# Turning the own jobs by transposes and summing their two halves on VectorE

## The chip, the cores and the metric

The kernel runs on the 8 cores of one Trainium2 chip. All eight run the same program at the same time; a core reads all weights, works on its own slice of the tokens and writes its own outputs. There is no exchange between cores. The metric is the device time of the slowest core, in microseconds (us). Of each core the engines TensorE (PE, with its weight loads as PEld), VectorE (DVE), ScalarE (ACT) and GpSimd (POOL) run their own instruction streams side by side, and SyncE (SP) issues the transfers of the weights.

## The reference

One layer of an encoder, for 256 prompt tokens and 64 sample tokens, width 2048, in float32. Cut to what matters here (left out: the three branches mLSTM, sparse attention and cross attention, and the causal convolution of width 3):

```python
def mixer(x, pos, past, mstate, mem_k, mem_v, topk, g_mix, w_in, b_ig, b_fg, w_branch, w_out):
    xn = rmsnorm(x, g_mix)
    (mq, mk, mv, mo, mi, mf, aq, ak, av, iq, ik, iw, cq, gt) = split_in(xn @ w_in)
    ...
    branches = jnp.stack([branch_a, branch_b, branch_c], axis=2)
    proj = jnp.einsum('btnc,ncd->btnd', branches, w_branch)
    gates = jax.nn.sigmoid(gt.reshape(B, T, N_BRANCH, D_MODEL))
    merged = jnp.sum(gates * proj, axis=2)
    return merged @ w_out, (k_new, v_new, ki_new), new_mstate

def conv_ffn(x, conv_prev, g_ffn, w_up, conv_w, conv_b, w_down):
    u = rmsnorm(x, g_ffn) @ w_up
    ...
    return (jax.nn.silu(gate) * val) @ w_down, ext[:, -(CONV_W - 1):]
```

Each core computes all keys, values and states, but queries, gates, branches and the feed-forward part for its own tokens alone: 40, with 4 more ahead of them for the convolution, R = 44 in all.

## The kernel before

**Units.** The weights come as 588 units, mostly 128 x 1024 floats (512 KB). SP issues each unit's transfer into a ring of raw slots (10 at first, 20 from unit 264 on, later 24); a slot is free again when TensorE has used its unit (`w_used`). ScalarE casts the unit to its high part `w_hi` (a ring of 5), VectorE subtracts and writes the low part `w_lo` over the raw slot. ScalarE's and VectorE's `split(t + 4)` stands at the start of their slot `t`, while TensorE multiplies unit `t` in its slot `t`. The activations are split into high and low parts too.

**Jobs.** A job is a block of 512 output columns. A job of kind own (33 in the first phase: cq, iq, aq, g, mq, mo and br0 to br2; later out, up, down) has the 44 high and 44 low token columns as its stationary side, so its bank holds 88 rows x 512: the products of the high and of the low activations, which have yet to be added. Own jobs of 8 units (br0 to br2: 4 units) are mixed with ctx jobs, whose units have four times the matmuls. mem_k and mem_v are of the first 56 units.

**After an own job.** Four steps, each put by `schedule()` into a slot counted from the job's last unit:

- `evict` (slot last): ScalarE copies the bank to `out_tokens`, in the code `gs[:, j.n % 2, :]`, 88 x 512, two buffers. For aq and iq GpSimd rotates it (`rope_own`).
- `turn` (last + 2; + 4 for aq and iq, + 3 for br0 to br2): TensorE multiplies four column blocks of `out_tokens` (stationary, 88 x 128) with `II` (88 x 44, two unit matrices one over the other), which turns the block and adds its halves at once. The four results, 128 x 44 each, stand in the bank `TB`. Each of these float32 matmuls makes two records in the trace.
- `take` (same slot as the turn): ScalarE reads `TB`, with a copy to `cqT`, `aqT`, `qT`, `iqd` or with tanh to `gate_tanh`, `o_tanh`. For br0 to br2 VectorE takes, multiplying with the gate and summing into `merged`.
- The next turn waits for `t_read`, which the take counts up.

Slots set the order on every engine; nothing is moved at run time. Because an engine's stream is in order, a take that waits for its turn holds back the casts behind it. Steps of attention, scans and selections stand in the same slots: `select` runs ten rounds of MAX and MATCH_REPLACE on VectorE, one in three slots, and `k_turn` turns keys on TensorE with `turn_`, a plain transpose against the identity `ident`.

## Time and profile before

| | us |
|---|---|
| median of 3 runs | 1062.87 (1062.62 to 1065.49) |
| the profiled execution | 1059.73 |
| its span on the slowest core (core 1) | 1057.9 |
| spans of the eight cores | 1050.7 to 1057.9 |
| TensorE busy | 923.0 (87%) |
| VectorE busy | 854.5 (81%) |
| ScalarE busy | 740.9 (70%) |
| bytes moved | 321.65 MB, 304 GB/s on average |

The profiled execution took 1059.73 us, of which 1057.9 are the span from first to last instruction; it is 3.1 us under the median of the timed runs. A busy share over the whole span mixes stages: the first phase (units 0 to 323, up to about 637 us) holds the own jobs in question, and the second (up and down) follows. So the profile is read by stretches: which engine the chain of waits runs through there, how full the others are, and at which rate the weights come. Times of matmuls overlap, so the distance of two starts tells more than a duration.

### The profile page before, as it was taken

To read this page: it belongs to the slowest core of one execution; us is meant where nothing else is said; L and a number is where in the kernel's file an instruction comes from. 1 tells how busy PE (TensorE), PEld (TensorE's weight loads), DVE (VectorE), ACT (ScalarE), POOL (GpSimd) and SP (SyncE) were. 2 spreads that over 40 slices of the span, in tenths; PEclk is the share of its full clock that TensorE was granted. 3 is DMA by queue.
4 is the path that set the end of the run, shared out by engine and by line. 5 is a ranking of instruction groups with operands and counts; after the bars stand their busy time and mean duration, and the time that the engine had idled before them with its cause. 6 is when DMAs were issued, how large, how long until landed. Compare 5 with 4: busy or idle time off the path is not lost.

```text
span 1057.9 us, 12689 instructions; the slowest of 8 cores (1050.7 to 1057.9 us)
## 1 busy us (share of the span) xinstructions
PE 923.0 (87%) x4371; PEld 641.4 (61%) x4371; DVE 854.5 (81%) x1107; ACT 740.9 (70%) x976; POOL 51.9 (5%) x80
## 2 busy tenths in 40 slices
PE   5989988999999999999999887887877788777876
PEld 5967656886757776777775654544444444443443
DVE  4968876669998776577879979988888898987876
ACT  5547775777657675467768768887878877866674
POOL 0200013250000000200000000000000000000000
PEclk9989998999999998799999988899889988999998
DMA  8999898987987888489999999999999999999994
GB/s 262 321 313 293 275 281 252 322 254 272 305 310 275 277 294 283 139 291 328 337 326 338 329 338 330 333 325 323 342 322 346 327 329 337 327 339 327 338 328 173
DMA packets 88951, 321.65 MB, mean 304 GB/s; under 512 B 10388, under 2 KB 10592, under 8 KB 88376
## 3 DMA queue, kind: packets, MB, share of 16 engines
q1 hardware_dynamic: 86488, 312.69, 89.7%
q0 software_dynamic: 2400, 8.16, 2.3%
q8 instruction: 35, 0.57, 0.2%
q14 instruction: 28, 0.23, 0.1%
HBM read 316.39 MB, written 4.42 MB: 303 GB/s over the span
## 4 chain that ended last, share of the span: by engine, by line
PE 45%; DMA 24%; DVE 21%; ACT 6%; issue 3%; SPq 0%; ACTq 0%; DVEq 0%
PE bank L553 44%; DMA w_raw<-in_w 18%; DVE w_lo L1156 11%; DMA w_raw_more<-in_w 4%; ACT w_hi L901 3%; DVE w_lo_more L1156 2%; DMA w_raw_late<-in_w 1%; ACT conv L1006 1%; PE bank L556 1%; DVE conv L1317 1%; DVE score L1411 1%; DVE conv L1311 1%; DMA mem_raw<-in_memT 1%; DVE top L1409 1%; DVE score L1399 0%
## 5 line engine op out<-in xcount | busy, mean ns | idle before, releaser
L1156 DVE TENSOR_TENSOR w_lo<-w_raw,w_hi 128x1024 fp32r<-128x1024 f32 (+1 forms) x449 | 532.8, 1221 | 129.9 <-ACT w_hi L901 126.2
L901 ACT CAST w_hi<-w_raw 128x1024 fp32r<-128x1024 f32 (+1 forms) x449 | 455.1, 1042 | 140.5 <-DMA w_raw<-in_w 71.0
L553 PE MATMUL bank<-w_hi,h_parts 128*88 128x512 f32 x352 | 156.3, 444 | 54.4 <-DVE w_lo L1156 25.0
L553 PE MATMUL bank<-w_hi,x_own_parts 128*88 128x512 f32 x336 | 137.9, 411 | 6.1 <-DVE mem_kT L1254 4.7
L553 PE MATMUL bank<-w_lo,x_own_parts 128*88 128x512 f32 x336 | 134.1, 399 | 0.0
L553 PEld LDWEIGHTS bank<-w_hi,h_parts 128*88 128x88 f32 x352 | 59.0, 167 | 115.5 <-DVE w_lo L1156 43.1
L1156 DVE TENSOR_TENSOR w_lo_more<-w_raw_more,w_hi 128x1024 fp32r<-128x1024 f32 x83 | 99.5, 1222 | 19.2 <-ACT w_hi L901 18.3
L901 ACT CAST w_hi<-w_raw_more 128x1024 fp32r<-128x1024 f32 x83 | 85.4, 1047 | 24.5 <-DMA w_raw_more<-in_w 23.2
L553 PE MATMUL bank<-w_hi,y_parts 128*84 128x512 f32 x176 | 77.2, 439 | 24.6 <-DVE w_lo L1156 13.4
L1156 DVE TENSOR_TENSOR w_lo_late<-w_raw_late,w_hi 128x1024 fp32r<-128x1024 f32 x56 | 67.2, 1222 | 10.3 <-ACT w_hi L901 9.6
L553 PE MATMUL bank<-w_lo,h_parts 128*88 128x512 f32 x180 | 75.0, 416 | 0.0
L553 PE MATMUL bank<-w_hi,x_hi 128*128 128x512 f32 (+2 forms) x192 | 72.2, 376 | 2.7 <-DVE w_lo L1156 1.6
L553 PEld LDWEIGHTS bank<-w_hi,x_own_parts 128*88 128x88 f32 x336 | 53.0, 158 | 34.9 <-DVE w_lo L1156 8.2
L553 PE MATMUL bank<-w_hi,x_lo 128*128 128x512 f32 (+2 forms) x192 | 70.7, 368 | 0.0
L553 PE MATMUL bank<-w_lo,x_hi 128*128 128x512 f32 (+2 forms) x192 | 70.6, 368 | 0.0
L901 ACT CAST w_hi<-w_raw_late 128x1024 fp32r<-128x1024 f32 x56 | 58.2, 1046 | 17.4 <-DMA w_raw_late<-in_w 15.8
L553 PEld LDWEIGHTS bank<-w_hi,y_parts 128*84 128x84 f32 x176 | 28.0, 159 | 63.5 <-DVE w_lo L1156 29.7
L553 PEld LDWEIGHTS bank<-w_lo,x_own_parts 128*88 128x88 f32 x336 | 53.0, 158 | 21.3 <-issue 1.1
L553 PE MATMUL bank<-mem_hi,w_hi 128*128 128x256 f32 x128 | 37.9, 296 | 12.6 <-DVE w_lo L1156 12.6
L553 PEld LDWEIGHTS bank<-consts,out_tokens 88*128 88x128 f32 x296 | 41.0, 202 | 9.8 <-issue 3.6
L553 PE MATMUL bank<-w_lo,y_parts 128*84 128x512 f32 x110 | 45.6, 415 | 0.0
L553 PEld LDWEIGHTS bank<-w_hi,x_hi 128*128 128x128 f32 x192 | 37.2, 194 | 12.6 <-DVE w_lo L1156 3.4
(334 smaller groups left out, 1444.5 us busy)
## 6 DMA issues: line engine op xcount, KB each, us to landing
w_raw<-in_w SPq DMA_DIRECT2D x441, 512.0 KB, 8.7
w_raw_more<-in_w SPq DMA_DIRECT2D x83, 512.0 KB, 15.4
w_raw_late<-in_w SPq DMA_DIRECT2D x56, 512.0 KB, 16.1
w_raw<-in_w SPq DMA_DIRECT2D x8, 344.0 KB, 6.6
mem_raw<-in_memT SPq DMA_DIRECT2D x4, 512.0 KB, 10.8
x_raw<-in_xT SPq DMA_DIRECT2D x2, 1024.0 KB, 12.1
mem_kT<-in_cache_mem_kT POOLq DMA_DIRECT2D x1, 1024.0 KB, 14.4
cache_mem_v<-in_cache_mem_v POOLq DMA_DIRECT2D x1, 1024.0 KB, 18.6
```

The costliest lines, as they stand in the source:

```text
L553: return pe.matmul(out, lhsT, rhs, start=first, stop=last)
L556: return pe.transpose(out, in_, ident[0:in_.shape[0], 0:in_.shape[0]])
L901: act.copy(whi[:, u % NH, 0:FLOATS[u]], raw_of(u)).then_inc(s.w_hi, 1)
L1006: act.activation(cb[:, j.i % 2, f, :], in_[:, f, HALO:R], ACT.Identity, bias=ccols[:, 3, k:k + 1], scale=ccols[:, 2, k:k + 1])
L1156: dve.tensor_tensor(lo_of(u), raw_of(u), f32(whi[:, u % NH, 0:FLOATS[u]]), ALU.subtract).then_inc(s.w_lo, 1)
L1311: own_.did(dve.scalar_tensor_tensor(c[:, f, :], u[:, f, 1:R - 1], ccols[:, 1, k0 + f:k0 + f + 1], c[:, f, :], ALU.mult, ALU.add))
L1317: last = dve.scalar_tensor_tensor(c[:, f, :], u[:, f, 0:R - 2], ccols[:, 0, k0 + f:k0 + f + 1], c[:, f, :], ALU.mult, ALU.add)
L1409: own_.did(dve.max(top8[0:H2, :], score[0:H2, :]))
L1411: own_.did(dve.match_replace(score[0:H2, :], top8[0:H2, :], score[0:H2, :], TAKEN))
```

## The change

The 33 own jobs of the first phase are named in `ADDED`; out, up and down stay as they were.

- `turn` of an ADDED job makes four plain transposes against the identity. Their results are 128 x 88 and together fill 352 columns of `TB`, with high and low columns side by side and not added.
- A new step `add` in the turn's slot: VectorE waits for the turn and runs one `tensor_reduce` (add) over the pairs of columns, which lie 44 floats apart, out of `TB` into the job's own buffer of `out_tokens` (128 x 176 floats), and counts up `added`.
- `take` of an ADDED job stands one slot later, waits for `added`, and reads `out_tokens` in SBUF rather than `TB`.
- `evict` of the job after next waits in addition for `t_read`, since its buffer is now read by the take.

```diff
--- before.py
+++ after.py
@@ -67,6 +67,7 @@
 
 
 INPUTS = ("br0", "br1", "br2")
+ADDED = ("cq", "iq", "aq", "mq", "mo", "g") + INPUTS
 
 
 class Job:
@@ -206,7 +207,9 @@
             if j.name in ("aq", "iq"):
                 put(j.last, ("rope_own", j))
             put(j.last + late, ("turn", j))
-            put(j.last + late + 0, ("take", j))
+            if j.name in ADDED:
+                put(j.last + late, ("add", j))
+            put(j.last + late + (j.name in ADDED), ("take", j))
             if j.name in ("br0", "out"):
                 put(j.last + late + 2, ("merge", j))
             if j.name == "up":
@@ -291,8 +294,8 @@
             sem("own_squares"), sem("mem_hi"), sem("mem_lo"), sem("xc_hi"), sem("x_gain"), sem("squared"))
         self.mem_sum, self.x_sum, self.summed, self.var, self.root, self.inv = (
             sem("mem_sum"), sem("x_sum"), sem("summed"), sem("var"), sem("root"), sem("inv"))
-        self.evicted, self.roped, self.turned, self.t_read, self.mem_k_out, self.ctx_out = (
-            sem("evicted"), sem("roped"), sem("turned"), sem("t_read"), sem("mem_k_out"), sem("ctx_out"))
+        self.evicted, self.roped, self.turned, self.added, self.t_read, self.mem_k_out, self.ctx_out = (
+            sem("evicted"), sem("roped"), sem("turned"), sem("added"), sem("t_read"), sem("mem_k_out"), sem("ctx_out"))
         self.c_scored, self.c_max, self.c_exp, self.c_inv, self.c_turned, self.c_pT, self.c_rows, self.c_backed = (
             sem("c_scored"), sem("c_max"), sem("c_exp"), sem("c_inv"), sem("c_turned"), sem("c_pT"), sem("c_rows"), sem("c_backed"))
         self.c_valued, self.c_hi, self.c_lo, self.if_turned, self.gates, self.rows = (
@@ -463,6 +466,11 @@
         f32 = lambda ap: ap.bitcast(F32)
         heads = lambda ap, n: ap.rearrange("p (h c) -> p h c", h=n)
         ROWS = [H2 if j.name != "down" else 2 * RF for j in OWN]
+        ADD_NO = {j.n: n for n, j in enumerate(j for j in OWN if j.name in ADDED)}
+
+        def own_turned(j):
+
+            return heads(gs[:, j.n % 2, 0:4 * R] if j.name in ADDED else TB[:, 0:4 * R], 4)
         INPUT = {"br0": 0, "br1": 1, "br2": 2}
 
         def part_of(u, ring, more, late):
@@ -670,7 +678,8 @@
                     pe.wait_ge(s.state_in1 if j.i % 2 else s.state_in0, 16 * (j.i // 2 + 1))
                     m, both = H2 + 2, IIup[0:H2 + 2, :]
                 for f in range(4):
-                    last = mm(TB[:, f * w:f * w + w], gs[0:m, j.n % 2, f * P:f * P + P], both)
+                    x = gs[0:m, j.n % 2, f * P:f * P + P]
+                    last = turn_(TB[:, f * m:f * m + m], x) if j.name in ADDED else mm(TB[:, f * w:f * w + w], x, both)
                 last.then_inc(s.turned, 1)
 
             def c_scores(n):
@@ -945,6 +954,8 @@
                     m = ROWS[j.n]
                     if j.n >= 2:
                         act.wait_ge(s.turned, j.n - 1)
+                        if OWN[j.n - 2].name in ADDED:
+                            act.wait_ge(s.t_read, j.n - 1)
                     out, in_ = gs[0:m, j.n % 2, :], G[j.banks[0]][0:m, :]
                     if j.name in ("out", "down") or j.name in INPUT:
                         ins = act.copy(out, in_)
@@ -980,9 +991,11 @@
             def take(j):
                 if j.name in INPUT or j.name in ("out", "down"):
                     return
+                if j.name in ADDED:
+                    act.wait_ge(s.added, ADD_NO[j.n] + 1)
                 act.wait_ge(s.turned, j.n + 1)
                 four = slice(4 * j.i, 4 * j.i + 4)
-                in_ = heads(TB[:, 0:4 * R], 4)
+                in_ = own_turned(j)
                 if j.name == "mq" and j.i == 0:
                     act.wait_ge(s.logits, 4)
                 if j.name == "mo" and j.i == 0:
@@ -1254,12 +1267,18 @@
                     last = dve.tensor_tensor(kmT[:, 4 * j.i + 2 * e:4 * j.i + 2 * e + 2, 0:NMEM], heads(G[j.banks[e]][:, :], 2), row, ALU.mult)
                 last.then_inc(s.mem_k_out, 1)
 
+            def add(j):
+
+                dve.wait_ge(s.turned, j.n + 1)
+                hi_lo = TB[:, 0:4 * H2].rearrange("p (f e t) -> p f t e", f=4, e=2)
+                dve.tensor_reduce(own_turned(j), hi_lo, AX.X, ALU.add).then_inc(s.added, 1)
+
             def take(j):
                 four = slice(4 * j.i, 4 * j.i + 4)
-                in_ = heads(TB[:, 0:4 * R], 4)
+                in_ = own_turned(j)
                 if j.name in INPUT:
 
-                    dve.wait_ge(s.turned, j.n + 1)
+                    dve.wait_ge(s.added, ADD_NO[j.n] + 1)
                     b, sum_ = INPUT[j.name], acc[:, four, :]
                     gate = th[:, b * KT + 4 * j.i:b * KT + 4 * j.i + 4, :]
                     dve.scalar_tensor_tensor(sum_ if b == 2 else part[:, :, :], gate, 1.0, in_, ALU.add, ALU.mult).then_inc(s.t_read, 1)
@@ -1530,7 +1549,7 @@
                 mem_split(2 * u + 1)
                 split(u)
             stages = {"c_turn": c_turn, "c_back": c_back, "mem_split": mem_split, "own_parts": own_parts, "mem_squares": mem_squares, "x_squares": x_squares, "x_gain": x_gain, "x_split": x_split, "rms": rms, "evict": evict, "take": take,
-                      "merge": merge, "conv": conv, "gate_value": gate_value, "gated": gated,
+                      "add": add, "merge": merge, "conv": conv, "gate_value": gate_value, "gated": gated,
                       "finish": finish, "c_scores": c_scores, "gate_scan": gate_scan, "index_key": index_key,
                       "index": index, "select": select, "q_scores": q_scores, "q_values": q_values, "row_cols": row_cols,
                       "own_rows": own_rows, "decays": decays, "a_scores": a_scores, "a_out": a_out, "a_gate": a_gate, "a_state": a_state}
```

How the streams move, at three places. (Line numbers of the kernel after are higher.) ScalarE, from the eviction of the first cq job on; `c_qT` is its take. Before:

```order
L954 ACTIVATE out_tokens<-bank,own_rms 88x512
L901 CAST w_hi<-w_raw 128x1024 x2
L1009 COPY c_qT<-bank 128x176
L901 CAST w_hi<-w_raw 128x1024 x2
L921 ACTIVATE squares<-x_raw 128x4x256
```

After:

```order
L965 ACTIVATE out_tokens<-bank,own_rms 88x512
L910 CAST w_hi<-w_raw 128x1024 x3
L1022 COPY c_qT<-out_tokens 128x176
L910 CAST w_hi<-w_raw 128x1024
L930 ACTIVATE squares<-x_raw 128x4x256
```

The take stands behind one more cast. On VectorE, from the last score of the indexer into the selection, before:

```order
L1404 TENSOR_TENSOR score<-score,admissible 88x576
L1156 TENSOR_TENSOR w_lo<-w_raw,w_hi 128x1024 x2
L1409 MAX top_147<-score 88x8
L1411 MATCH_REPLACE score<-top_147,score 88x576
L1156 TENSOR_TENSOR w_lo<-w_raw,w_hi 128x1024 x3
L1409 MAX top_147<-score 88x8
L1411 MATCH_REPLACE score<-top_147,score 88x576
L1156 TENSOR_TENSOR w_lo<-w_raw,w_hi 128x1024 x3
L1409 MAX top_147<-score 88x8
L1411 MATCH_REPLACE score<-top_147,score 88x576
```

After:

```order
L1423 TENSOR_TENSOR score<-score,admissible 88x576
L1169 TENSOR_TENSOR w_lo<-w_raw,w_hi 128x1024 x2
L1274 TENSOR_REDUCE out_tokens<-bank 128x176
L1428 MAX top_147<-score 88x8
L1430 MATCH_REPLACE score<-top_147,score 88x576
L1169 TENSOR_TENSOR w_lo<-w_raw,w_hi 128x1024 x3
L1428 MAX top_147<-score 88x8
L1430 MATCH_REPLACE score<-top_147,score 88x576
L1169 TENSOR_TENSOR w_lo<-w_raw,w_hi 128x1024 x3
L1428 MAX top_147<-score 88x8
```

A reduce stands ahead of the first round; the next comes one round later. On VectorE at a br1 job (`w_lo_more` is the low part in a later slot of the ring; `merged_part` and `merged` are the take), before:

```order
L1156 TENSOR_TENSOR w_lo_more<-w_raw_more,w_hi 128x1024
L1265 SCALAR_TENSOR_TENSOR merged_part<-gate_tanh,bank 128x176
L1268 TENSOR_TENSOR merged<-merged,merged_part 128x176
L1156 TENSOR_TENSOR w_lo_more<-w_raw_more,w_hi 128x1024 x4
L1265 SCALAR_TENSOR_TENSOR merged_part<-gate_tanh,bank 128x176
L1268 TENSOR_TENSOR merged<-merged,merged_part 128x176
L1156 TENSOR_TENSOR w_lo_more<-w_raw_more,w_hi 128x1024 x4
```

After:

```order
L1169 TENSOR_TENSOR w_lo_more<-w_raw_more,w_hi 128x1024
L1274 TENSOR_REDUCE out_tokens<-bank 128x176
L1169 TENSOR_TENSOR w_lo_more<-w_raw_more,w_hi 128x1024
L1284 SCALAR_TENSOR_TENSOR merged_part<-gate_tanh,out_tokens 128x176
L1287 TENSOR_TENSOR merged<-merged,merged_part 128x176
L1169 TENSOR_TENSOR w_lo_more<-w_raw_more,w_hi 128x1024 x3
L1274 TENSOR_REDUCE out_tokens<-bank 128x176
L1169 TENSOR_TENSOR w_lo_more<-w_raw_more,w_hi 128x1024
```

Each branch job of four units now has a reduce, a unit's low part, and then its take.

## Rows read from the trace of the kernel before

**Rows 1.** The page: transfer rate in 40 slices of 26.4 us, GB/s.

```profile
GB/s 262 321 313 293 275 281 252 322 254 272 305 310 275 277 294 283 139 291 328 337 326 338 329 338 330 333 325 323 342 322 346 327 329 337 327 339 327 338 328 173
```

**Rows 2.** Stretches: width, PE, PEld, DVE, ACT, POOL busy (count); clock, DMA share, GB/s.

```profile
90.00:108.00 18.00, 16.75 (x78) 12.62 (x76) 15.66 (x19) 13.68 (x18) 0.00 (x0) 1.00 0.88 283
...
163.00:245.00 82.00, 78.69 (x454) 66.20 (x453) 54.00 (x62) 55.19 (x79) 29.81 (x49) 0.94 0.89 282
245.00:319.00 74.00, 71.30 (x320) 49.45 (x318) 71.20 (x88) 48.63 (x65) 0.00 (x0) 1.00 0.88 294
319.00:405.00 86.00, 85.58 (x435) 63.90 (x434) 68.40 (x77) 59.27 (x81) 0.96 (x2) 1.00 0.86 287
...
437.00:455.00 18.00, 18.00 (x115) 14.63 (x116) 15.24 (x14) 9.91 (x13) 6.92 (x3) 1.00 0.61 197
455.00:540.00 85.00, 84.62 (x398) 64.53 (x396) 63.44 (x57) 59.81 (x70) 0.00 (x0) 1.00 0.97 324
540.00:592.00 52.00, 46.80 (x271) 31.18 (x270) 49.43 (x74) 39.03 (x49) 1.14 (x2) 1.00 1.00 331
```

**Rows 3.** Same columns, out_tokens matmul records on TensorE alone; eight are one turn.

```profile
245.00:319.00 74.00, 3.94 (x32) 1.00 0.88 294
319.00:405.00 86.00, 4.93 (x40) 1.00 0.86 287
...
455.00:540.00 85.00, 6.45 (x54) 1.00 0.97 324
```

**Rows 4.** Chain of waits, 90 to 330: start us, us, what.

```profile
92.25 1.06 ACT w_hi L901
...
169.35 39.37 PE bank L553 x202
...
258.81 0.75 DVE score L1411
259.59 3.50 DVE w_lo L1156 x3
```

**Rows 5.** Timeline of TensorE, 191.4 to 193.3: start us, us, instructions; one turn.

```profile
191.87 0.99 PE L553 MATMUL bank<-consts,out_tokens 88*128 88x44 f32 x8
192.68 0.45 PE L553 MATMUL bank<-w_hi,x_own_parts 128*88 128x512 f32 x1
```

**Rows 6.** Timeline of TensorE, 318.3 to 319.3: five transposes of q_probs.

```profile
318.51 0.54 PE L556 MATMUL bank<-consts,q_probs 88*128 88x88 f32 x5
```

**Rows 7.** Timeline of TensorE, 169 to 171.5: a turn at half clock.

```profile
169.35 1.91 PE L553 MATMUL bank<-consts,out_tokens 88*128 88x44 f32 x8 [3.20 <-issue]
```

**Rows 8.** Timeline of TensorE, 420.5 to 423, at half clock: six transposes.

```profile
421.06 1.84 PE L556 MATMUL bank<-consts,k_tokens 128*128 128x128 f32 x6
422.83 0.73 PE L553 MATMUL bank<-w_hi,branch_parts 128*88 128x512 f32 x1
```

**Rows 9.** Groups of VectorE by line: busy us, mean ns, idle before.

```profile
L1341 DVE TENSOR_REDUCE q_stats<-q_probs 88x1 f32<-88x576 f32 x4 | 3.0, 750 | 0.1
L1285 DVE TENSOR_REDUCE own_square_sum<-h_square 128x44 f32<-128x704 f32 x2 | 2.8, 1446 | 0.0
...
L1353 DVE TENSOR_REDUCE c_stats<-bank 98x1 f32<-98x256 f32 x2 | 0.8, 417 | 0.0
```

**Rows 10.** Timeline of ScalarE, 88 to 97: wait for the first turn.

```profile
92.05 0.31 ACT L1009 COPY c_qT<-bank 128x176 f32<-128x176 f32 x1 [2.37 <-PE bank L553]
```

**Rows 11.** Chain of waits, 540 to 640: two branch jobs on VectorE.

```profile
554.89 0.26 DVE merged_part L1265
555.17 0.35 DVE merged L1268
555.55 4.63 DVE w_lo_more L1156 x4
560.18 0.26 DVE merged_part L1265
```

**Rows 12.** Chain of waits, 319 to 541: its end.

```profile
478.96 58.83 PE bank L553 x272
```

## The prediction

> **What bounds the kernel now.** I read the 40 slices first. From the 19th slice (476 us) to the last but one the weights come at 322 to 346 GB/s; before that mostly at 250 to 320, with a hole of 139 in the 17th [rows 1]. So the last 55% of the span go by the transfers: an engine that gets faster there only waits longer. What the change saves counts as far as it makes the transfers start earlier before that point, and the 33 turns lie on both sides of it.
>
> Then the stretches between the turning points of the chain of waits [rows 2]. 163 to 245, 319 to 405 and 437 to 540: TensorE is busy 96 to 100% of the time, VectorE 66 to 85%, and the chain runs through TensorE, as in its piece of 39.37 us from 169.35 [rows 4] and the one of 58.83 us from 478.96 [rows 12]. 245 to 319: VectorE is busy 71.2 of 74 us and the chain runs through it, in rounds of three low parts (3.50 us) and one selection step [rows 4]. 540 to 592: VectorE 49.4 of 52, and the chain is branch jobs, 0.26 + 0.35 + 4.63 = 5.3 us from one job's take to the next [rows 11]; but the transfers are full there (share 1.00, 331 GB/s), a unit of 0.524 MB takes 0.524/331 = 1.58 us and four of them 6.3 us, so VectorE is catching up with weights that landed earlier, not setting the rate. By the count of records the turns are spread 1, 1, 1, 4, 4, 5, 1, 2, 6 and 8 over the stretches up to 592; three of these counts are in [rows 3].
>
> **The turn on TensorE.** Now: eight records, and the next unit's first matmul starts 192.68 - 191.87 = 0.81 us after the first of them, though they end 0.99 us after it: a tail of 0.18 [rows 5]. After: four transposes with 88 rows and 88 columns. The kernel has this very shape in the turning of q_probs: five of them in 0.54 us, less the tail 0.36, so 0.07 each and four in 0.3 us [rows 6]. A turn saves 0.5 us at full clock. Two turns run at half clock: one is 1.91 us wide instead of 0.99, so some 1.6 to the next start [rows 7]. Six transposes of k_tokens at half clock take 422.83 - 421.06 = 1.77 us, 0.3 each, with up to 128 columns [rows 8]; 88 columns lie between 0.2 and 0.3, four between 0.8 and 1.2. I take 0.7 us saved.
>
> **The sum on VectorE.** No row shows a reduce over pairs 44 floats apart. The bounds: a contiguous reduce out of PSUM costs 417 ns for 256 elements and one in SBUF 750 for 576, which is 1.04 ns an element and 150 ns fixed; 352 elements give 0.52 us. The reduce over h_square, whose elements also lie 44 floats apart, costs 1446 ns for 704, so 1.84 ns an element; 352 give 0.80 us [rows 9]. I take 0.80, since the stride is the same, and keep 0.52.
>
> The Trainium skill, page "SBUF — State Buffer", section "Door 1: The DMA port swizzle", says that SBUF is read in lines of 16 bytes, and PSUM in lines of 8 bytes, and that an access that changes line each time pays a penalty. The slow h_square row agrees for SBUF; no row here shows it for PSUM. By this rule the reduce is at the 0.80 end and the forecast stands; without it the sum would be 1.4 us lower.
>
> **Where the sum lies.** VectorE waits at `add` for the turn of its slot. Behind it stands the next low part, which needs the cast that ScalarE can only begin when TensorE has used unit t. The turn ends 0.5 us after that, the sum at 1.3 at most, the cast at 1.06. So where TensorE sets the pace the sum costs 0.2 us of a VectorE that has 15 to 34% to spare: nothing. Where VectorE sets the pace there is no wait, but the whole 0.80 is added.
>
> **The take.** ScalarE now stands idle for the turn, 2.37 us at the first one, then copies for 0.31, and only then casts again [rows 10]; in the chain this is why the cast at 92.25 starts late [rows 4]. With the take one slot later the cast starts sooner by the turn (0.81) and by the 0.20 from the take's start to its own, 1.0 us in all, and VectorE follows it. Where VectorE is behind, the take waits for VectorE instead: ScalarE is up to four units ahead of it, and this lead is lost at each of the four turns of 245 to 319. After it a take (0.3 us) and a cast (1.06) stand against one low part (1.2): I put 0.3 us to each, between 0 and a whole cast. A take from SBUF instead of PSUM, the wait of `evict` for `t_read` and the branch takes one slot later I put at nothing: what they wait for lies three units back. No transfer and no step of GpSimd moves.
>
> **The sum, stretch by stretch.** 90 to 108, one turn, cast sooner: -1.0. 108 to 147, one turn on a busy TensorE: -0.5. 147 to 163, one turn while VectorE splits x: +0.8. 163 to 245: the half clock turn -0.7 and three others -1.5. 245 to 319, four sums and four lost leads: 4 x (0.80 + 0.3) = +4.4. 319 to 405, five turns: -2.5. 405 to 437, one at half clock: -0.7. 437 to 455, two: -1.0. Up to here -2.7 us. 455 to 540: six turns save 3.0 us of TensorE's time, but the transfers are at 324 GB/s and reach 331 to 342 later, so they can follow for 2 to 5% of 85 us; I take half, -1.5. 540 to 592: eight sums bring the branch job to 5.3 + 0.8 = 6.1 us, still under the 6.3 of its transfers: nothing. If that cover is gone they cost up to 6.4. After 592 nothing changes. Sum -4.2 us: 1059.7 becomes 1055.5 for the profiled execution, and the median, 3.1 us above it, 1062.9 - 4.2 = 1058.7. With the cheap reduce (5 x 0.28 = 1.4 less) 1057.3.
>
> **Rival 1, more is gained.** The reduce costs 0.52, ScalarE's lost lead nothing, and the transfers follow TensorE entirely up to 540: -7.9 (all gains before 455) - 3.0 + 5 x 0.52 = -8.3, so 1054.6. For it: TensorE's chain is whole from 478.96 to 538. Against it: the stride of h_square.
>
> **Rival 2, the gain is eaten.** The transfers do not follow in 455 to 540 (-2.7 is left), and the branch job loses half its cover, because 6.1 against 6.3 leaves 0.2 for evictions, state outputs and merges: +3.2. Together +0.5, 1063.4; with no cover at all +3.7, 1066.6. For it: VectorE at 95% there. Against it: full transfers.
>
> **Rival 3, slower.** ScalarE's new wait for `added`. A take holds back the cast behind it until VectorE has come to the sum; where the lead was used elsewhere (evictions, copies of keys) a whole cast, 1.06 us, comes to lie on the path. There are 21 takes on ScalarE. The gains are 9.4, the five uncovered sums 4.0, so it decides from (9.4 - 4.0 + 3.2)/1.06 = nine exposed casts on; with eleven the sum is -9.4 + 4.0 + 11.7 = +6.3, 1069.2. Against it: outside the VectorE stretches ScalarE is idle 30% and VectorE keeps up.
>
> **Rival 4, the clock.** In 405 to 437, where the wide transposes stand, TensorE runs in part at half clock [rows 8]. If the clock fell to 1.2 GHz behind the turns, matmuls would take twice their 0.216 us (58.83 us for 272) [rows 12], a unit of four 0.86 us more; one unit behind each of the 19 turns on a busy TensorE gives +16.3, with the sum +12.1, 1075. The rows speak against it: 319 to 405 holds four groups of q_probs transposes and its clock is 1.00 [rows 2].
> The Trainium skill, page "TensorE: Matmul & The Clock Gate", section "Part 4: PE-mode transpose", says that the full clock does not engage for transpose mode. By that rule this rival gains; the 1.00 of 319 to 405 does not agree with it for short groups.
>
> **How the numbers follow.** Forecast 39% (own range 1056.5 to 1060.5), rival 1 16%, rival 2 30%, rival 3 10%, rival 4 5%. A measurement of this kernel can tell about 0.3% (3.2 us) from no change. Of the forecast 34 points lie beyond that and 5 within; of rival 2 25 within and 5 slower. Faster 50%, same 30%, slower 20%. The range leaves out rivals 3 and 4 and the far end of rival 1: 1053 to 1067.
>
> **What would show it.** Right: four records a turn and 0.3 us to the next start; a reduce near 0.8 us; the first take without ScalarE's 2.4 us; 245 to 319 longer by about 4 us, the TensorE stretches shorter by 0.5 a turn; the slices from 540 on unchanged but earlier. Wrong: a reduce well off 0.5 to 0.8; a slice from the 19th on under 320 GB/s (VectorE has become the bound); ScalarE waiting for the reduce between 319 and 540; a clock below 1.00 behind turns.

## The result

The changed kernel runs in 1057.16 us (median of 5 runs, 1055.92 to 1090.29), the kernel before, measured beside it, in 1063.37. The ratio is 0.9935, 95% interval 0.9918 to 0.9951: faster by 6.9 us, between 5.2 and 8.7. The forecast was -4.2 us, 1058.7; the time lies 1.5 us under it and inside the range of 1053 to 1067. The direction held. The size held in part by luck: one stretch was put at -0.7 us and gave some 4, and other terms that were off, some each way, brought the total back near the forecast. (In some executions of any kernel the cores of one die show a lower granted clock and take longer, as in the 1090.29, and so in E5's profile, of which only what lies between 400 and 440 us is used; the ratios leave such runs out.)

The profiled execution of the changed kernel took 1058.04 us, its slowest core (core 6) 1056.3. The eight spans have a mean of 1051.4, against 1054.1 before. That is only 2.7 us, because single executions differ by some us from core to core: a second profile of the same changed kernel (run E12 below) has a mean of 1046.9. So I compare stretches, not ends. A stretch "from unit a to unit b" is the time from the end of unit a's low part on VectorE (`w_lo`) to that of unit b, read in the timeline of each core, mean of eight. The low parts run up to four units ahead of TensorE.

| stretch (units) | what lies there | before | after |
|---|---|---|---|
| 24 to 56 | first two turns | 59.6 | 60.1 |
| 56 to 90 | three turns, split of x | 66.9 | 65.9 |
| 90 to 112 | two turns | 48.0 | 46.9 |
| 112 to 146 | selection, four turns | 61.4 | 63.8 |
| 146 to 198 | q_probs, five turns | 93.2 | 91.5 |
| 204 to 208 | turning of the keys | 16.6 | 12.8 |
| 208 to 228 | next four turns | 34.4 | 33.6 |
| 228 to 264 | g 0 to 3, four turns | 58.6 | 57.7 |
| 264 to 291 | br1 and br0, six of eight turns | 44.6 | 45.7 |

One row moves more than all others: four units at the turning of the keys.

### The profile after

The page of the kernel after: rates in 40 slices, as in [rows 1].

```profile
GB/s 264 328 328 327 229 288 264 323 286 248 316 292 259 297 304 275 149 328 330 331 322 337 323 326 335 331 334 322 336 322 334 338 321 339 319 337 329 333 337 143
```

From the 18th slice to the last but one 321 to 339 GB/s, but for 319 in the 35th, and a hole of 149 in the 17th: the second half still goes by the transfers, as it did before. On that page TensorE is busy 903.1 us (923.0 before), VectorE 870.8 (854.5) and ScalarE 743.9 (740.9); VectorE's 16.3 more are in the main the 33 reduces (17.1 us).

Stretches of core 1, as in [rows 2], each shifted by the 5 to 6 us by which this core is ahead.

```profile
240.00:313.50 73.50, 66.93 (x290) 44.97 (x290) 70.87 (x90) 46.12 (x60) 0.00 (x0) 1.00 0.93 289
313.50:399.00 85.50, 84.26 (x421) 61.57 (x419) 71.34 (x83) 60.89 (x82) 0.97 (x2) 1.00 0.94 292
...
449.00:534.00 85.00, 81.85 (x414) 60.14 (x412) 69.42 (x77) 62.18 (x70) 0.00 (x0) 1.00 1.00 331
```

VectorE fills the selection stretch as before (70.87 of 73.5) and has more to do wherever turns lie (71.34 of 85.5, was 68.40 of 86). The transfers stand at 1.00 from 449 us on.

TensorE's timeline of core 1: one turn and the next unit, as in [rows 5].

```profile
186.85 0.47 PE L564 MATMUL bank<-consts,out_tokens 88*128 88x88 f32 x4
187.10 0.44 PE L561 MATMUL bank<-w_hi,x_own_parts 128*88 128x512 f32 x1
```

From the first record to the next unit 0.25 us, where it was 0.81. TensorE's instructions of the transposes' line (ns least, median, most; first and last start):

```profile
L564 PE MATMUL bank<-consts,out_tokens x132: 237/239/378, 86.7 to 572.2; 88*128 88x88 f32 x132
```

132 records are 33 turns of four. Next, groups by line and shape (busy us, mean ns, idle before and what ended it), of VectorE and then of ScalarE.

```profile
L1274 DVE TENSOR_REDUCE out_tokens<-bank 128x176 f32<-128x352 f32 x33 | 17.1, 517 | 1.9 <-PE bank L564 1.9
```

```profile
L1006 ACT ACTIVATE gate_tanh<-out_tokens 128x176 f32<-128x176 f32 x12 | 4.2, 352 | 13.0 <-DVE out_tokens L1274 13.0
...
L1022 ACT COPY c_qT<-out_tokens 128x176 f32<-128x176 f32 x2 | 0.7, 340 | 3.0 <-DVE out_tokens L1274 3.0
```

The reduce costs 517 ns for 352 elements out of PSUM. The two bounds were 0.52 and 0.80 [rows 9]; it sits on the lower one to within 1%. The first take, c_qT, which had waited 2.37 us in one piece [rows 10], now stands behind one more cast and waits 0.29 us; both c_qT copies together still wait 3.0 us, now for the reduce (4.8 us for the turn before). ScalarE's 13.0 us before the gate_tanh takes were 5.2 us before: this is the new wait of rival 3. 10 us of it lie in the selection.

VectorE's timeline of core 1 at the second reduce of the selection.

```profile
269.85 0.52 DVE L1274 TENSOR_REDUCE out_tokens<-bank 128x176 f32<-128x352 f32 x1
270.28 1.22 DVE L1169 TENSOR_TENSOR w_lo<-w_raw,w_hi 128x1024 fp32r<-128x1024 f32 x1
271.72 1.23 DVE L1169 TENSOR_TENSOR w_lo<-w_raw,w_hi 128x1024 fp32r<-128x1024 f32 x1 [0.22 <-ACT w_hi L910]
```

And ScalarE's timeline there.

```profile
270.40 0.35 ACT L1006 ACTIVATE gate_tanh<-out_tokens 128x176 f32<-128x176 f32 x1 [3.34 <-DVE out_tokens L1274]
```

ScalarE waits 3.34 us for the reduce that VectorE has queued behind its rounds. Of that wait only 0.22 us comes out again on VectorE, ahead of the low part at 271.72: ScalarE's lead of several units covers the rest.

The ten rounds of the selection, MAX8, first and last start, core 1 (before: 258.0 to 304.4).

```profile
L1428 DVE MAX8 top<-score x10: 747/750/752, 251.9 to 299.6; 88x8 f32<-88x576 f32 x10
```

47.7 us where it was 46.4: three of the four reduces lie between the first and the last round.

The chain of waits of core 1 in the branch jobs, as in [rows 11].

```profile
542.21 0.26 DVE merged_part L1284
542.49 0.35 DVE merged L1287
542.87 3.49 DVE w_lo_more L1169 x3
546.36 0.44 DVE out_tokens L1274
546.80 1.13 DVE w_lo_more L1169
547.93 0.26 DVE merged_part L1284
```

One job from take to take is now 547.93 - 542.21 = 5.72 us. It was 560.18 - 554.89 = 5.29 [rows 11].

TensorE, granted clock (third number from the end: PEclk) from 400 to 440 us, cores 1 and 6 of the kernel after.

```profile
core 1: us, PE busy (x), PEclk, DMA share, GB/s
400.00:440.00 40.00, 37.37 (x192) 0.96 0.68 214
...
core 6: us, PE busy (x), PEclk, DMA share, GB/s
400.00:440.00 40.00, 37.38 (x182) 0.83 0.59 197
```

The same of the kernel before, cores 1 and 2.

```profile
core 1: us, PE busy (x), PEclk, DMA share, GB/s
400.00:440.00 40.00, 37.37 (x156) 0.79 0.61 213
...
core 2: us, PE busy (x), PEclk, DMA share, GB/s
400.00:440.00 40.00, 37.37 (x187) 0.91 0.61 202
```

The clock has two levels here, 1.00 and half, so the mean gives the time at half clock: (1 - 0.79) x 40 / 0.5 = 17 us on core 1 of the kernel before (cores 0, 4 and 5 alike), 0.91 makes 7 us (cores 2, 3, 6, 7), and after 0.96 makes 3 us (five cores), 1.00 nothing (cores 2 and 7) and 0.83 makes 14 us (core 6). This is where the stretch of units 204 to 208 loses its time: 18.7 us on a core with 17 us at half clock, 14.6 with 7, 12.7 with 3 and 11.1 with none. Where it starts, in TensorE's timeline of the kernel before, core 1:

```profile
413.74 0.39 PE L553 MATMUL bank<-w_lo,x_sample_parts 128*128 128x512 f32 x1
416.76 0.46 PE L553 MATMUL bank<-w_hi,branch_parts 128*88 128x512 f32 x1 [2.63 <-ACT out_tokens L954]
...
417.75 1.74 PE L553 MATMUL bank<-consts,out_tokens 88*128 88x44 f32 x8
...
419.78 0.63 PE L553 MATMUL bank<-w_lo,branch_parts 128*88 128x512 f32 x1
420.21 0.63 PE L553 MATMUL bank<-w_hi,branch_parts 128*88 128x512 f32 x1
```

TensorE is idle for 2.63 us ahead of the first br2 unit, because its bank is free only when ScalarE has copied `out_tokens` out of it. 1 us later, in the turn of mo 1, the clock has fallen: from there on the matmuls of a unit start 0.43 us apart instead of 0.23. The idle time is still there in the kernel after (2.63 us on core 1 too). So the change did not take the cause away; it made what follows shorter.

### The profile page after: what moved, and what is told of

Its sections match the earlier page's. It is cut to its first block, busy times and chain, and to the rows that moved or that the text cites. A ratio compares the mean times of both kernels' runs of the same rounds, so it can differ in the third digit from the quotient of the medians.

```text
span 1056.3 us, 12495 instructions; the slowest of 8 cores (1045.8 to 1056.3 us)
## 1 busy us (share of the span) xinstructions
PE 903.1 (86%) x4239; PEld 615.2 (58%) x4239; DVE 870.8 (82%) x1140; ACT 743.9 (70%) x976; POOL 51.6 (5%) x80
## 4 chain that ended last, share of the span: by engine, by line
PE 40%; DMA 25%; DVE 24%; ACT 6%; issue 4%; SPq 1%; ACTq 0%; DVEq 0%
PE bank L561 39%; DMA w_raw<-in_w 20%; DVE w_lo L1169 11%; ACT w_hi L910 3%; DMA w_raw_late<-in_w 3%; DMA w_raw_more<-in_w 3%; DVE w_lo_more L1169 3%; PE bank L564 2%; ACT conv L1019 1%; DVE conv L1336 1%; DVE conv L1330 1%; DVE w_lo_late L1169 1%; DVE score L1430 1%; DVE out_tokens L1274 1%; DVE top L1428 1%
## 5 line engine op out<-in xcount | busy, mean ns | idle before, releaser
L1169 DVE TENSOR_TENSOR w_lo_more<-w_raw_more,w_hi 128x1024 fp32r<-128x1024 f32 x83 | 99.5, 1220 | 16.3 <-ACT w_hi L910 15.2
L910 ACT CAST w_hi<-w_raw_late 128x1024 fp32r<-128x1024 f32 x56 | 58.1, 1047 | 19.0 <-DMA w_raw_late<-in_w 16.3
L561 PEld LDWEIGHTS bank<-w_hi,x_hi 128*128 128x128 f32 x192 | 37.1, 193 | 15.2 <-DVE w_lo L1169 6.8
L561 PE MATMUL bank<-w_hi,branch_parts 128*88 128x512 f32 x96 | 41.0, 427 | 4.0 <-ACT out_tokens L965 2.6
```

The source lines that it names most:

```text
L561: return pe.matmul(out, lhsT, rhs, start=first, stop=last)
L910: act.copy(whi[:, u % NH, 0:FLOATS[u]], raw_of(u)).then_inc(s.w_hi, 1)
L1169: dve.tensor_tensor(lo_of(u), raw_of(u), f32(whi[:, u % NH, 0:FLOATS[u]]), ALU.subtract).then_inc(s.w_lo, 1)
```

## The experiments

Three theories stood after the result. **Turns** (the forecast's own): 0.5 us for each turn on a busy TensorE, less the sums where VectorE sets the pace. **Clock**: most of the gain is the shorter half clock in the turning of the keys. **Take**: ScalarE released later or earlier makes the difference. In the expectations below Turns is theory A or T, Clock B or K, and Take C. Experiments E1 to E8 ran on a chip on which every kernel has further long stretches at a reduced clock (mean 0.91 to 0.94 in each, the kernel before 1070 to 1078 us); E9 to E12 on one like the first. So each is given as a ratio to runs of the kernel before on the same chip.

**E1, transposes without the sum.** The take reads the high columns alone out of the bank; the low ones are left out, so all that is turned lacks its low part.

```diff
-            if j.name in ADDED:
-                put(j.last + late, ("add", j))
...
+            if j.name in ADDED:
+                return TB[:, 0:4 * H2].rearrange("p (f e t) -> p f e t", f=4, e=2)[:, :, 0, :]
```

> Transposes as in the change, take one slot later, but no sum: the takes read the high columns alone out of the bank, so the low parts of the own jobs are left out of the result. It shows what the sum on VectorE costs. Theory A (the sum costs its 0.52 us where VectorE sets the pace): the ten selection rounds, first to last start, take about 2 us less than in the changed kernel (47.7 there, 46.4 in the kernel before), the branch stretch 1 to 2 us less, and the time is 0 to 3 us under that of the changed kernel, 1054 to 1057. Theory B (the gain of the change is the clock in the key turning alone, whatever VectorE does): the selection is shorter too, but the time stays at 1057. Theory C (ScalarE's wait for the sum is what costs in the selection): the same 2 us, but the waits of gate_tanh for out_tokens are gone and ScalarE is no longer idle before the takes there.

Measured: ratio 0.9917 (0.9900 to 0.9934), 1.9 us less than the change. The selection stretch is back at 61.4, the branch stretch at 44.8 us. So all 33 sums together cost about 2 us of the 17 us that they run. (By the times alone E1 and the change can't be told apart; the shorter stretches and E3 below bear the 2 us out.)

**E2, the take one slot later alone,** with the old turn.

```diff
-            put(j.last + late + 0, ("take", j))
+            put(j.last + late + (j.name not in ("out", "up", "down")), ("take", j))
```

> The kernel before with one thing alone: the takes of the 33 own jobs stand one slot later. TensorE still makes eight records a turn and VectorE has no sum. Theory A (TensorE's shorter turns make the gain, the take's move only 1 us at the first job): 1061 to 1063, the stretches of TensorE as long as before. Theory C (ScalarE's release is most of the gain): 1057 to 1059, with the stretch from the first selection round back to the first c_qT shorter by 3 us or more. Theory B (clock in the key turning): the kT copies take 15.2 us on some cores and 11.1 on others as before, whatever moves; if they are at 8 to 10 on all cores, moving the take alone changes the clock there.

Measured: 1.0002 (0.9983 to 1.0021). The later take gives nothing beyond the 2 us to which this can tell. As a cause of 7 us theory Take falls.

**E3, the sum twice,** the first into the unused part of the buffer.

```diff
+                dve.tensor_reduce(heads(gs[:, j.n % 2, 256:256 + 4 * R], 4), hi_lo, AX.X, ALU.add)
                 dve.tensor_reduce(own_turned(j), hi_lo, AX.X, ALU.add).then_inc(s.added, 1)
```

> The changed kernel with the sum made twice (the first into unused columns of the same buffer): 33 more reduces of 0.52 us on VectorE. Theory A: only those in the selection (4), in the splitting of x (1) and in the branch stretch (8, partly covered by transfers) count: selection rounds +2 us to about 50, end +2.5 to +5 against the changed kernel, 1060 to 1062. Rival (VectorE is near the bound everywhere in the first phase): 33 x 0.52 = +17, 1074. Theory B: no change of the end beyond the key turning's clock, 1057.

Measured: 0.9957 (0.9944 to 0.9971), 2.3 us above the change. The selection grows by 1.7 us to 65.5 and the branch stretch to 48.7 (46.6 in E6, the changed kernel's sums on the same chip); from unit 146 to 198 it stays (93.8 against 93.9). VectorE's instructions of the MAX8 rounds, core 1:

```profile
L1429 DVE MAX8 top<-score x10: 744/749/752, 256.8 to 305.3; 88x8 f32<-88x576 f32 x10
```

48.5 us for the rounds, three more reduces in them. A sum costs 0.3 to 0.4 us where VectorE sets the pace and nothing from 146 to 198: the places are as forecast. By the times, E3 lies 0.40% above E1, 4.3 us for 66 sums, and the two intervals do not meet.

**E4, the change undone where VectorE sets the pace:** the four jobs of the selection and the eight of br1 and br0.

```diff
+SKIP = (('g', 9), ('g', 8), ('g', 4), ('g', 5), ('br1', 0), ..., ('br0', 3))
+def added(j):
+    return j.name in ADDED and (j.name, j.i) not in SKIP
```

> The changed kernel with the change undone for the jobs whose sum falls where VectorE sets the pace: the four g jobs turned in the selection and the eight of br1 and br0; the other 21 jobs keep transposes and sums. Theory A: selection rounds back to 46.4 us (2.4 less up to unit 146), branch stretch back to that of before; time 1053 to 1056, under the changed kernel's 1057. Rival (branch and selection are covered by the transfers or by TensorE anyway): 1057, the same as the changed kernel. Theory B: 1057, and whatever the kT copies' clock gives.

Measured: 0.9916 (0.9899 to 0.9933), as good as no sum at all (E1). Selection 61.5, branch stretch 44.9. Half of the forecast's theory is confirmed by E1, E3 and E4: the price side. (E4's time alone is not clear of the change's.) None of them says where the gain comes from. That is what the next six are for.

**E5 and E6, TensorE's idle time filled.** Twelve matmuls on data that is there, into the free bank `TB`, ahead of the wait; in the kernel before (E5) and in the changed one (E6). Nothing of the computation changes.

```diff
             def begin(j):
+                if j.name == "br2" and j.i == 0:
+                    pe.wait_ge(s.t_read, job("mo", 0).n + 1)
+                    for _ in range(12):
+                        mm(TB[0:H2, 0:5 * H2], xst[:, 0, :], xst[:, 1:6, :].rearrange("p k t -> p (k t)"))
```

> The kernel before with twelve more matmuls of 128x88 by 128x440 on TensorE, on data that is there, into the free bank of the turns, just ahead of the first br2 unit, where TensorE stood idle for 2.6 us and after which its granted clock fell to half (17.1 us of it on four cores, 6.8 on the others). The computation is unchanged. They fill the idle time (12 x 0.19 = 2.2 us). Theory K (most of the change's gain is the shorter half clock in the turning of the keys): the clock stays up, the stretch from unit 204 to 208 falls from 16.6 us to about 11 to 12.5, and the kernel is 4 to 5 us faster (ratio 0.995 to 0.997). Theory T (the shorter half clock only lets a core come earlier to a stretch that other things pace, the gain comes from the turns): the stretch gets shorter, the time does not (ratio 0.999 to 1.001). Third: the clock falls all the same, the stretch stays at 15 to 18 us, ratio 1.000.

> The changed kernel with the same twelve matmuls in the same place. Unit 204 to 208 was 12.8 us in the mean, with 3.4 us of half clock on five cores, none on two, 13.7 on one. Theory K: all cores at 11 to 12, 1 to 2 us under the changed kernel (ratio to the kernel before 0.991 to 0.993). Theory T: as the changed kernel, 0.9935. Together with the fill alone it says how the two gains add.

Measured: E5 0.9947 (0.9929 to 0.9965), E6 0.9895 (0.9876 to 0.9915). TensorE's timeline of E5, core 0, the last unit before, the filling and the first br2 unit:

```profile
413.67 0.40 PE L553 MATMUL bank<-w_lo,x_sample_parts 128*128 128x512 f32 x1
413.91 2.55 PE L553 MATMUL bank<-x_own_parts 128*88 128x440 f32 x12
416.69 0.46 PE L553 MATMUL bank<-w_hi,branch_parts 128*88 128x512 f32 x1 [0.23 <-ACT out_tokens L958]
```

And the clock of its core 0 from 400 to 440 us.

```profile
core 0: us, PE busy (x), PEclk, DMA share, GB/s
400.00:440.00 40.00, 39.77 (x223) 1.00 0.71 241
```

1.00 on all eight cores, and 12.0 us from unit 204 to 208. Twelve useless matmuls make the kernel before 5.7 us faster; with them the half clock is gone, and the time is 0.53% less, nearly what the whole change brings. The idle time of 2.6 us is what lets the clock fall. The stretch itself shows a smaller part of it: 13.8 and 15.2 us in the profiles of E2 and E8, which have the old turn of mo 1 on this chip, against 12.0. In E6 the filling takes some 4 us off the change too, more than the 1 to 2 expected and than the 1.6 us by which its stretch shrinks (12.8 to 11.2); where the rest comes from I cannot show.

E6 against E5 also limits what the half clock can explain. In both the clock is 1.00 on all eight cores from 400 to 440 us, so the turn of mo 1 has none left to shorten there, and the change still takes 0.52% off, some 5.6 us; the two intervals do not meet. The profiles on this chip show where the other turns give time. From unit 56 to 90 the kernels with the new turns (E1, E3, E4, E6, E7) take 66.2 to 67.5 us, E2 and E8 with the old ones there 68.6 and 69.2; from 146 to 198 it is 92.6 to 94.0 against 95.5 in both.

**E7 and E8, the change in two halves:** for the 18 turns up to br2 0 alone (E7), and for the 15 after them alone (E8). Same edit as E4 with other names in SKIP.

> The change for the 18 turns ahead of unit 208 or so (cq, iq, aq, all g from 4 on, mq, mo, and the first br2), and the old turn and take for the 15 after it. The forecast's theory (the turns up to 455 us give -2.7, those of 455 to 540 up to -3, the branch jobs 0 or a loss): 1 to 3 us slower than the change, ratio 0.995 to 0.997. Theory K: as the change or better, since the branch stretch (45.7 against 44.6 us from unit 264 to 291) is undone: ratio 0.992 to 0.994.

> The old turn and take for the 18 turns ahead, the change for the 15 after them alone (br2 1 to 3, g 0 to 3, br1, br0). The forecast's theory: 1 to 2 us faster than the kernel before (ratio 0.998 to 0.999). Theory K: nothing, or slower by the sums of the branch jobs (ratio 0.999 to 1.002). From 228 to 264 the stretch should be 1 us shorter, from 264 to 291 1 us longer, both as in the change.

Measured: E7 0.9931 (0.9915 to 0.9948), E8 1.0005 (0.9978 to 1.0032). The late half does nothing that can be told (0.27% either way): from unit 228 to 264 it is 1.7 us shorter than in E7 (60.9 against 62.6), from 264 to 291 1.6 longer (46.4 against 44.8). So the gain lies with the 18 turns ahead.

**E9 and E10, one turn.** E9 is the change with mo 1 left as before, E10 the kernel before with the change for mo 1 alone. Of the 33 turns this is the one that stands 1 us behind the idle time.

> The change with the last own job of the x phase (mo 1) left as before: its turn, eight records and 0.81 us, stands one unit behind the 2.6 us in which TensorE is idle. Every other turn is changed. Theory P (this one shorter turn is why the half clock behind the gap lasts less): the stretch from unit 204 to 208 goes back to 15 to 19 us on half of the cores, mean 15 or more, and the ratio to the kernel before is 0.997 to 0.998 instead of 0.9935. Theory Q (what counts is when a core comes to the gap, which all turns ahead of it shift): mean 12.5 to 14.5, ratio 0.993 to 0.995.

> The kernel before with the change for the job mo 1 alone. Theory P: the stretch from unit 204 to 208 is 11 to 14 us, ratio 0.995 to 0.997 from a single turn. Theory Q: as in the kernel before, 14 to 19 us, ratio 0.999 to 1.000.

Measured: E9 0.9995 (0.9966 to 1.0023), E10 0.9951 (0.9935 to 0.9968). One turn gives 5 us, and in its profile the cores lead those of before by 5.0 us at unit 216 (1.0 of it already at unit 204) and by 5.3 at the end. Thirty-two changed turns give nothing that this interval can tell from none, but it leaves room for 3.6 us: E9's median of 1058.60 us is 2.1 under that of the kernel before, and its profile leads by 2.8 us at unit 291, of which 0.7 come from units 204 to 208. The 2 us between E10 and the whole change are within the intervals. So on this chip one turn gives most of the gain; that the others give none is not shown, and E6 against E5 shows the contrary for the other chip. TensorE's timeline of E9, core 1 (old turn):

```profile
410.25 0.46 PE L566 MATMUL bank<-w_hi,branch_parts 128*88 128x512 f32 x1 [2.63 <-ACT out_tokens L970]
...
411.25 1.33 PE L566 MATMUL bank<-consts,out_tokens 88*128 88x44 f32 x8
...
416.45 0.63 PE L566 MATMUL bank<-w_lo,branch_parts 128*88 128x512 f32 x1
416.88 0.63 PE L566 MATMUL bank<-w_hi,branch_parts 128*88 128x512 f32 x1
...
417.73 1.50 PE L569 MATMUL bank<-consts,k_tokens 128*128 128x128 f32 x6
```

And of E10, core 1 (new turn):

```profile
409.59 0.47 PE L566 MATMUL bank<-w_hi,branch_parts 128*88 128x512 f32 x1 [2.62 <-ACT out_tokens L970]
...
410.86 0.79 PE L569 MATMUL bank<-consts,out_tokens 88*128 88x88 f32 x4
...
414.49 0.47 PE L566 MATMUL bank<-w_hi,branch_parts 128*88 128x512 f32 x1
414.80 0.40 PE L566 MATMUL bank<-w_lo,branch_parts 128*88 128x512 f32 x1
415.03 0.40 PE L566 MATMUL bank<-w_hi,branch_parts 128*88 128x512 f32 x1
```

The idle time ahead is the same (2.63 and 2.62 us). In E9 the matmuls of the third unit start 0.43 us apart, up to the six transposes at 417.73. In E10 those of the third unit, from 414.49 on, start 0.23 apart again. Granted clock of E9 from 400 to 440 us, cores 0 and 2 (core 1 reads 0.91):

```profile
core 0: us, PE busy (x), PEclk, DMA share, GB/s
400.00:440.00 40.00, 37.37 (x203) 0.96 0.70 231
...
core 2: us, PE busy (x), PEclk, DMA share, GB/s
400.00:440.00 40.00, 37.38 (x166) 0.79 0.56 188
```

E10, core 1; the other seven read 0.96 too.

```profile
core 1: us, PE busy (x), PEclk, DMA share, GB/s
400.00:440.00 40.00, 37.38 (x196) 0.96 0.63 201
```

E9 shows the kernel before again: 3 us at half clock on one core, 7 on four, 17 on three, and 16.0 us from unit 204 to 208. With the short turn every core of E10 is at 3 us and the stretch is 12.7.

How long the half clock lasts also goes with how soon it sets in. The traces of core 1, same columns: the kernel before, from the restart at 416.76 to the fall and from the fall to the rise, and then the same of E10, from the restart at 409.59 on.

```profile
416.76:417.78 1.02, 1.02 (x5) 1.00 0.01 4
417.78:434.85 17.07, 17.07 (x51) 0.50 0.37 124
...
409.59:410.25 0.66, 0.66 (x3) 1.00 0.98 403
410.25:413.66 3.41, 3.41 (x13) 0.50 0.48 145
```

On the sixteen cores of the kernel before and of E9, the clock falls 0.9 to 1.0 us behind the restart on seven and is down for 17 us, 1.3 to 1.5 behind it on eight and is down for 7, and 1.9 behind it on one and is down for 3. In E10 it falls 0.7 to 1.2 us behind it on all eight cores, and is down for 3. So E10 does not owe its short half clock to a better moment of the fall: at about that moment the old turn had 17 us. On six of its cores the clock falls before the turn's first record (on core 1 at 410.25, the turn at 410.86), so the turn does not bring the fall about; it changes how long it lasts.

**E11, both at once:** E4 and the filling of E5.

> Both together: the change undone for the four jobs of the selection and the eight of br1 and br0, where VectorE sets the pace, and the twelve filling matmuls ahead of br2. The skipping alone gave 0.9916, the fill on the change 0.9895. If both add, 146 fast stretches: 61.4 us from unit 112 to 146, 11.2 from 204 to 208, 44.9 from 264 to 291, ratio 0.987 to 0.989, some 4 to 6 us under the change. If the transfers hold the rest, 0.989 to 0.990.

Measured: 0.9917 (0.9886 to 0.9949), median 1050.09 us of 6 runs, four of them between 1048.88 and 1050.53; one at 1059.66 widens the interval, and the sixth, 1076.85, is not in it. The stretches are as expected: 61.4, 11.2 and 44.2 us. Against the change on the same chip (E12, 1052.87) it is 2.8 us by the medians, less than the 4 to 6 expected; and E6 has the lower ratio, 0.9895. All of these intervals overlap: both beat the kernel before by 9 to 11 us, but which is the better one is not shown. (The "146 fast stretches" of the expectation is a slip of the pen.)

**E12, the change again** on this chip.

> The changed kernel itself once more, beside the three others on this chip, where long stretches at a reduced clock lie in every kernel. 0.9935 as measured first if its gain does not hang on the chip; 204 to 208 between 11 and 17 us by core; nearer to 0.996 if the gain in the turning of the keys came by the chance of one profile.

Measured: 0.9929 (0.9915 to 0.9942). 1.00 on one core and 0.96 on seven between 400 and 440 us; 12.5 us from unit 204 to 208. The shorter half clock is no chance of one profile. (The long stretches at a reduced clock that the expectation names are those of the chip of E1 to E8.) In the seven profiles with the new turn of mo 1 and nothing filled (the change twice, E1, E3, E4, E7, E10) 52 of 56 cores had it for 3 us or not at all; in the four with the old turn (the kernel before, E2, E8, E9) 11 of 32 had, ten of them on the chip of E1 to E8, in E2 and E8.

## Why the forecast was right in sign, and which of its steps failed

**What bounds the kernel** held: the transfers from 455 us on, VectorE in the selection, TensorE around it.

**The turn** held: 0.81 to 0.25 us, forecast 0.3.

**405 to 437, "one at half clock: -0.7"** is the step that failed, and on the first chip it carried the result. I had read the half clock as given [rows 8] and costed only the turn's own length in it. The stretch of units 204 to 208 fell by 3.8 us in one pair of profiles and by 4.1 in the other; E10, with this one turn, gained 0.49%, 5.2 us. The rows were at hand: four cores of the kernel before at half clock for 17 us and four for 7 in the same code says that its length is not fixed, but the prediction goes by the slowest core alone.

**The stretches up to 405** summed to -1.0 in the forecast, and the trace has -0.9 up to unit 198 (second profile -2.1). The parts are less even. Two turns from unit 90 to 112 took off 1.1 us, 0.55 each as forecast; five turns from 146 to 198 took off 1.7 of the 2.5. E9, in which all turns but one are changed, is 0.9995, so its time does not show this part as a gain on the first chip; on the other E6 against E5 shows the turns as a gain (5.6 us for all 33).

**The sum's price, "I take 0.80"** was wrong: 0.517 us. The bound from the contiguous reduces was the price.
The Trainium skill, page "SBUF — State Buffer", section "Door 1: The DMA port swizzle", ties its penalty for changing lines to SBUF, and of PSUM it says that access which is not contiguous slows matmuls. The prediction carried this over to a reduce, and the trace does not bear that out: pairs 44 floats apart, read out of PSUM, cost the contiguous price here.

**245 to 319, +4.4** was too much: +2.4. Four sums are 4 x 0.52 = 2.1; the lost lead of ScalarE, put at 0.3 a turn, came out at 0.1. E3 adds 1.7 for four more sums.

**The take, -1.0 at 90 to 108:** not seen. Units 24 to 56, where it lies, took 59.6 us before and 60.1 after (59.7 in the second profile), and E2, which moves only the take, is 1.0002.

**455 to 540, -1.5; 540 to 592, 0** were too good: about -0.9 and +1.2 in the trace, together +0.3, and 1.0005 for both alone (E8), which can't tell the two totals apart. The take-to-take time of a branch job rose by 0.43 us, less than forecast (0.8), but it was not hidden.

**The rivals.** Rival 1 named the change no worse than the forecast (-8.3 against a measured -6.9) and had the cheap reduce right, but for its other half, transfers that follow up to 540 and give 3.0 us, the trace has 0.9 and E8 no gain. Rival 2 was half right: the branch jobs have no full cover. Rival 3: the wait is there, 13.0 us before the gate_tanh takes, and costs 0.1 us where it was to cost a cast. Rival 4 had the right cause with the wrong sign: the clock does hang on the turns, at one place, and the transposes help it. At the other turns it was what it had been before. The forecast's own signs of being wrong were there in part: a clock below 1.00 behind this turn, ScalarE waiting 0.2 to 0.8 us for the reduce at five takes between 319 and 540, and the one slice of 319 GB/s.
The Trainium skill, page "TensorE: Matmul & The Clock Gate", section "Part 4: PE-mode transpose", says that the full clock does not engage for transpose mode; E10, where four transposes stand in place of eight matmul records and the half clock behind them is 3 us on every core instead of 7 or 17, speaks against using that rule as a price here. So does the length of six transposes of k_tokens, from the first to the next unit: 1.77 us at granted clock 0.50 [rows 8], 1.09 at 1.00 (core 1 of the kernel after, 416.97 to 418.06).

**What stays open.** Why a turn that is 0.56 us shorter ends the half clock sooner: whether by its length or because its records are transposes. E2 and E1 exclude the later take and the sum. A turn of the old kind and the new length was not tried. Nor is it shown why the half clock lasts longer where it sets in sooner; in E2's profile two cores do not follow this (10 us where it set in 2.1 us behind the restart, 14 where it set in ahead of it). One profile is a sample: that of E2 has 3 us or less on six of its eight cores, with the old turn, while its time is that of the kernel before. And the share of the single turn is measured on one chip alone: there it gives 5.2 of 7.5 us (E10, E12), while on the other, with no half clock left in this stretch, the change still gives 5.6 (E6 against E5). Neither the change itself nor E10 was run on that other chip.

## What to carry to other kernels

Read the granted clock of every core ahead of a change, not only of the slowest: a stretch at half clock whose length differs between cores that run the same code is time that a small edit near it can give or take, many times its own length. Look then for what TensorE waited for just ahead of it; filling that idle time with matmuls that nobody needs was worth 5.7 us here, nearly as much as the change itself. And where each saving is a fraction of a per cent, change one place alone, on each chip that is used: on one chip most of the effect put down to 33 turns came from one, on the other the turns gave time with that one's effect gone.

## What the runs showed of the hardware

- A DVE reduce over pairs of columns 44 floats apart out of PSUM took 517 ns for 352 elements, the price of contiguous reads, while the reduce over elements 44 floats apart in SBUF costs 1.84 ns an element [rows 9].
- After 2.6 us without a matmul TensorE's clock fell to half 0.9 to 1.5 us behind the restart (the kernel before). It stayed there for 7 us on four cores and 17 on the other four of the same program; with twelve matmuls of 128 x 440 in the gap, which leave 0.23 us idle, it stayed up from unit 204 to 208 on all 8 cores (E5, and again in E6 and E11).
- Four float32 transposes of 88 x 88 let the next unit start 0.25 us behind the first of them; the eight records of the same turn by matmuls needed 0.81.
- Where the old turn stood behind that restart, an early fall (0.9 to 1.0 us) went with 17 us at half clock and a later one (1.3 to 1.5) with 7, on fifteen of sixteen cores; with four transposes there it was 3 us at falls of 0.7 to 1.2 (E10).
- ScalarE's tanh of 128 x 176 took 352 ns out of SBUF and 318 ns out of PSUM.
